# Key scores of a whole batch in one pass from block-transposed pages, in one inference step of a hybrid decoder

## The chip, the cores and the metric

One core of one Trainium2 chip runs the whole step as one program. The metric is the device time of one execution in microseconds, the median of several runs; lower is better. All matrix multiplications run on TensorE (PE in the profile; PEld is its weight load). VectorE is DVE, ScalarE is ACT, GpSimd is POOL, and SP is the engine that issues nearly all DMAs.

## The reference, cut to what matters

Eight samples decode 4 tokens each (DEC_BATCH 8, DEC_SEQ 4, together NS = 32 rows), beside a prompt of 256 tokens, so every dense product has 288 columns. Per sample there are 8 heads of 128 dimensions and a paged cache of 8 pages of 128 keys and values. Each query keeps 3 of 4 past blocks of 256 keys (by the mean key) and its own block:

```python
u = sigmoid(g_m) * (h_m @ W['w_proj_m']) + sigmoid(g_a) * (h_a @ W['w_proj_a'])
x = x + u @ W['w_out']
# h_a, for the samples:
gate = einsum('bthd,bnhd->bthn', q, mean_of_block(k))     # top 3 of 4 past blocks
s = einsum('bthd,bthnkd->bthnk', q, k_gathered) - slope * dist   # ALiBi
out = einsum('bthnk,bthnkd->bthd', softmax(s), v_gathered)
```

g_m and g_a are two gates of 2048 outputs each from the same normed input xn (columns W_GM and W_GA of `w_in`).

## The kernel before, in words

**Dense products.** A dense product is a row of tiles of 128 outputs. Weights arrive in slices of 256 outputs (2048 KB) in one of three slots `raw[0..2]`. ACT rounds a half of a slice to `w_hi` (`hi`, line 690), DVE takes the rest as `w_lo` (`lo`, line 1131), and PE runs 48 matmuls of 288 columns for a tile (`tile` = `tile_hi`, lines 1867 and 1868, then `tile_lo`, line 1875); `half_tile` (lines 2138 to 2142) is the same with 8 instead of 16 steps, 24 matmuls. There are two `w_hi`/`w_lo` pairs and two PSUM banks for results. `p_gm` is the gate g_m with w_proj_m (the latter from its own buffer `w_pm_raw`), `p_ga` is g_a with w_proj_a.

**The attention of the samples.** `d_batch(b)` runs for b = 0..7. On each engine it is a hand-written order, held together by semaphores. Slots 1 and 2 hold the 8 pages of a batch as a ring of four pieces `ring(r)`, two pages each (512 KB a page). On PE one batch is: the first tile of g_m; `rows_t` of the batch before; then page by page 8 transposes of 128x128 (line 1883) into PSUM, copied to SBUF by ACT (line 898, even pages) or DVE (line 1457, odd pages), and 8 products with the padded queries `qpad` of the page before (line 1879); the second tile of g_m; a half tile of w_proj_m; the transposes of P; a half tile; and the products of P with the value pages. The four groups of 32 PSUM rows hold two heads each. As soon as a piece of the ring is read by PE, the count `kv_read[r]` lets SP load value pages into it (`pages`, lines 500 to 504), and after the value products the next batch's keys.

**Softmax.** DVE works on 128 rows x 1056 columns: block sums, the choice of blocks, ALiBi, the maximum (lines 1462 to 1479); ACT takes exponents (line 928); DVE scales by the reciprocal sum (line 1484).

**Order on SP.** In the loop over batches: g_m slice b+1, value pages of b, w_proj_m slice b+1, key pages of b+1. SP waits in order, so whatever stands behind a wait waits too.

**After the batches** `ga_body` runs 8 times: two tiles of g_a and two half tiles of w_proj_a, with the gate's reciprocal (line 1432) and the sum into `x_u` (lines 1519, 1522) on DVE. Then w_out begins.

**Ahead of the batches** the attention of the prompt ends (`mo_body(4, ..)`); the first tile of g_m and the first key pages are loaded meanwhile.

Of the kernel before, what the change touches and what calls it, by code (L numbers as in the profile page):

```python
# [38 lines left out]
UNIT = KT * 256  # L39
CONST = dict(ident=128, cadd=384, cdist=384, sadd=32, tri=128, tris=32, lastp=128, lasts=32,  # L40
# [4 lines left out]
def constants():  # L45
# [28 lines left out]
    r = np.arange(NS)  # L74
    h, t = r // TS, r % TS
    dec = np.full((NS, PAST + OWN + NS), NEG, np.float32)
    dec[:, :PAST] = -slope[h][:, None] * (PAST + t[:, None] - np.arange(PAST)[None])
    own = np.arange(TS)[None]
    dec[:, PAST + OWN:PAST + NS] = np.where(own <= t[:, None], -slope[h][:, None] * (t[:, None] - own), NEG)
    return blob, np.tile(dec, (GROUPS, 1))  # L80
# [86 lines left out]
def build(nc, a, o):  # L167
# [9 lines left out]
    p_ga = Phase(plan, 8, [two] * 2, 4, 4, (0, 1))  # L177
# [14 lines left out]
    with ctx:  # L192
# [16 lines left out]
        raw = [put(f"raw{s}", [P, UNIT]) for s in range(SLOTS)]  # L209
# [70 lines left out]
        top[0] += 3 * 4 * 2 * NT  # L280
        pX, pXT = put("a_P", [P, 2, 384]), put("a_PT", [P, 2, 384])
# [3 lines left out]


        dtab = put("d_table", [P, PAST + OWN + NS])
        ptab = put("d_pages", [1, NB * PAGES], I32)
        moba_end = top[0]
        top[0] = s0 + 4 * (2 * H * NS + H * P)  # L290
        KTb = [put(f"d_KT{n}", [P, 4, P]) for n in range(2)]
        qpad = put("d_qpad", [P, H * (NS + TS)])
        gs, geq, pen = put("d_gate", [P, BLOCKS]), put("d_eq", [P, BLOCKS]), put("d_pen", [P, BLOCKS])
        dmn, dmx, dsum = put("d_min", [P, 1]), put("d_max", [P, 1]), put("d_sum", [P, 1])
        dp_at = top[0]
        DP = put("d_P", [P, PAST + NS])
        KTb2 = [at(f"d_KT2{n}", [P, 4, P], dp_at + n * 4 * 4 * P) for n in range(2)]
        PT = at("d_PT", [P, PAGES, P], dp_at)
        PTown = put("d_PT_own", [NS, P])
        hrow = put("d_hrow", [P, 2 * P])  # L300
        hsd = put("d_h", [P, H, NS])
        assert top[0] <= s0 + 4 * KT * NT
        top[0] = s0 + 4 * KT * NT
        pm_w = put("w_pm_raw", [P, H * 256])
        assert top[0] <= moba_end - 4 * (PAST + OWN + NS) - 4 * NB * PAGES


        U = at("x_um", [P, KT, NT], xT_at)
# [60 lines left out]
        def sems(prefix, names):  # L369
# [24 lines left out]
        (a_s1, a_x, a_p, a_pn, a_ptr, a_ptc, a_pv, a_tmp, a_hi, a_lo, a_ktr, a_kc, a_vtr, a_vc, a_ks, a_vs, a_vcp) = sems(  # L394
            "a_", "scores x_ready p_ready p_scaled p_transposed pt_copied pv tmp_ready h_hi h_lo k_transposed k_copied "
            "v_transposed v_copied k_stored v_stored v_sample_copied")
        (d_tab, d_pg, d_q, d_tr, d_ss, d_kta, d_ktd, d_sc, d_sm, d_p, d_pn, d_ptr, d_ptc, d_pv, d_va, d_ht, d_h,
         d_hi, d_lo) = sems("d_", "table_in pages_in q_ready k_transposed scores_done k_copied_even k_copied_odd scores_of_batch "
            "exponents_ready p_ready p_scaled p_transposed pt_copied pv "
            "h_rows h_transposed h_ready h_hi h_lo")  # L400
        x_u, x_uhi, x_ulo, x_out, x_back = sems("x_", "u_ready u_hi u_lo stored loaded_again")
        kv_landed = [sem(f"pages_landed{r}") for r in range(4)]
        kv_read = [sem(f"pages_read{r}") for r in range(4)]
# [10 lines left out]
        y_ms, y_ln, y_r0, y_r = range(1, 5)  # L414
        block = ctx.enter_context(nc.Block())
# [25 lines left out]
        def pa_src(j):  # L441
            return src256(p_ga.slot(1), j)[:, 0:H]
# [6 lines left out]
        def _(sp):  # L449
# [33 lines left out]
            sp.dma_start(dtab[:], a["dec"]).then_inc(d_tab, 16)  # L483
# [14 lines left out]
            def pages(b, r, cache, read_before):  # L498

                hold(sp, kv_read[r], read_before)  # L500
                for n in range(2):
# [4 lines left out]
            for r in range(4):  # L506
                sp.wait_ge(slot_read[1 + r // 2], ring_free[1 + r // 2])
                pages(0, r, a["cache_k"], 0)
# [5 lines left out]
            with sp.Fori(0, NB - 1) as b:  # L514
                gm_load(b + 1)
                for r in range(4):
                    pages(b, r, a["cache_v"], b * 2 + 1)
# [608 lines left out]
        def _(dve):  # L1126
# [318 lines left out]
            def d_batch(b, first):  # L1445
# [4 lines left out]
                if not first:  # L1450
                    rows_in(b)
# [985 lines left out]
```

## Time and profile before

| what | value |
|---|---|
| runs | 2094.08, 2093.78, 2090.11 us; median 2093.78 |
| span of the profiled execution | 2090.8 us |
| median less that span | 3.0 us |
| PE busy | 2025.4 us (97%) |
| DVE, ACT busy | 1236.5 us (59%), 778.0 us (37%) |
| DMA moved | 384.82 MB, mean 184 GB/s |

The profiled execution has no time of its own beside its span; the runs' times differ from that span by -0.7 to +3.3 us. A line of the profile gives start, duration, engine, line of the code, operation and operands. A matmul of fp32 data shows as two matmul records, so eight products of a page show as x16. Records of PE overlap, so what a piece of work costs is read from the start of its first record to the start of the next piece.

### The profile page before, as it was taken

How to read it: one execution, taken by the hardware profiler on the slowest of the kernel's cores; microseconds unless marked ns; L12 is line 12 of the kernel's file. 1: busy time of each engine (PE TensorE's matmuls, PEld its weight loads, DVE VectorE, ACT ScalarE, POOL GpSimd, SP SyncE). 2: the span in 40 equal slices, each digit the busy share in tenths (PEclk: the TensorE clock that was granted, in tenths of full speed). 3: DMA queues.
4: the chain of work that ended last, by engine and by line, in shares of the span. 5: the costliest groups of instructions: out<-in, count | busy, mean ns of one | idle time of the engine just before them, and what ended most of it. 6: DMA issues, size and time to landing. Idle time of an engine off the chain costs nothing.

```text
span 2090.8 us, 40528 instructions
## 1 busy us (share of the span) xinstructions
PE 2025.4 (97%) x16322; PEld 1940.8 (93%) x16322; DVE 1236.5 (59%) x1500; ACT 778.0 (37%) x951; POOL 174.4 (8%) x195
## 2 busy tenths in 40 slices
PE   6999999999999999999999989999999999999997
PEld 6988989998888889999998789999999999999997
DVE  6365456444655756666665586666644566666444
ACT  4243334344333333333443443333333333333333
POOL 4010101110000000000830050000000000000000
PEclk8999999999999999999999999999999999999998
DMA  8435636454888785656464634555455554544552
GB/s 269 149 94 161 203 112 195 137 185 163 300 296 323 283 310 196 192 179 213 144 214 155 212 121 161 163 168 169 142 168 164 190 162 160 160 160 155 167 166 100
DMA packets 305637, 384.82 MB, mean 184 GB/s; under 512 B 6162, under 2 KB 278834, under 8 KB 304770
## 3 DMA queue, kind: packets, MB, share of 16 engines
q1 hardware_dynamic: 300178, 365.62, 52.8%
q0 software_dynamic: 4896, 18.13, 2.8%
q8 instruction: 50, 0.82, 0.2%
q10 hardware_dynamic: 496, 0.11, 0.0%
q14 instruction: 17, 0.14, 0.0%
HBM read 370.96 MB, written 12.88 MB: 184 GB/s over the span
## 4 chain that ended last, share of the span: by engine, by line
PE 88%; DVE 3%; ACT 3%; DMA 2%; POOL 2%; issue 1%; ACTq 0%; DVEq 0%; SPq 0%; POOLq 0%
PE bank L1867 20%; PE bank L1868 19%; PE bank L1875 19%; PE bank L1879 6%; PE bank L1883 5%; PE bank L2378 5%; PE bank L2377 4%; PE bank L2382 4%; DMA raw<-w_in_dram 2%; ACT w_hi L690 2%; PE bank L2138 1%; PE bank L2139 1%; PE bank L2142 1%; DVE w_lo L1131 1%; POOL f_sum L653 1%
## 5 line engine op out<-in xcount | busy, mean ns | idle before, releaser
L1131 DVE TENSOR_TENSOR w_lo<-raw,w_hi 128x2048 fp32r<-128x2048 f32 (+2 forms) x289 | 608.7, 2109 | 475.6 <-ACT w_hi L690 468.5
L1867 PE MATMUL bank<-xn_hi,w_hi 128*128 128x288 f32 x3120 | 850.7, 300 | 16.4 <-DVE xn_lo L1579 5.6
L1868 PE MATMUL bank<-xn_lo,w_hi 128*128 128x288 f32 x3120 | 844.2, 297 | 0.0
L690 ACT ACTIVATE w_hi<-raw 128x2048 fp32r<-128x2048 f32 (+2 forms) x289 | 504.2, 1746 | 671.0 <-PE bank L1875 453.2
L1867 PEld LDWEIGHTS bank<-xn_hi,w_hi 128*128 128x128 f32 x3120 | 590.8, 189 | 28.4 <-issue 12.8
L1868 PEld LDWEIGHTS bank<-xn_lo,w_hi 128*128 128x128 f32 x3120 | 590.3, 189 | 0.1
L1875 PE MATMUL bank<-xn_hi,w_lo 128*128 128x288 f32 x3120 | 446.7, 296 | 2.5 <-DVE w_lo L1131 2.5
L1875 PEld LDWEIGHTS bank<-xn_hi,w_lo 128*128 128x128 f32 x3120 | 426.0, 189 | 2.7 <-DVE w_lo L1131 2.7
L2377 PE MATMUL bank<-f_hi,w_hi 128*128 128x288 f32 x704 | 191.4, 296 | 0.0
L2378 PE MATMUL bank<-f_lo,w_hi 128*128 128x288 f32 x704 | 190.9, 297 | 0.0
L2377 PEld LDWEIGHTS bank<-f_hi,w_hi 128*128 128x128 f32 x704 | 132.5, 188 | 0.1
L2378 PEld LDWEIGHTS bank<-f_lo,w_hi 128*128 128x128 f32 x704 | 132.5, 188 | 0.0
L2382 PE MATMUL bank<-f_hi,w_lo 128*128 128x288 f32 x704 | 103.1, 294 | 0.0
L2382 PEld LDWEIGHTS bank<-f_hi,w_lo 128*128 128x128 f32 x704 | 96.4, 188 | 0.0
L1741 DVE RECIPROCAL f_e<-f_e 128x288 f32<-128x288 f32 x44 | 85.9, 1953 | 1.5
L1883 PE MATMUL bank<-consts,raw 128*128 128x128 f32 x608 | 81.8, 278 | 0.9 <-DVE d_qpad L1446 0.9
L1883 PEld LDWEIGHTS bank<-consts,raw 128*128 128x128 f32 x608 | 65.6, 140 | 13.4 <-issue 12.3
L1457 DVE COPY d_KT<-bank 128x512 f32<-128x512 f32 x64 | 41.2, 686 | 53.0 <-PE bank L1883 53.0
L898 ACT ACTIVATE d_KT<-bank 128x512 f32<-128x512 f32 x64 | 34.7, 594 | 94.1 <-PE bank L1883 94.1
L1432 DVE RECIPROCAL x_gates<-x_gates 128x288 f32<-128x288 f32 (+1 forms) x24 | 61.3, 2554 | 0.8
L675 POOL DMA_DIRECT2D y_gain<-norm_final_dram x1 | 0.6, 582 | 699.3 <-PE bank L1875 699.3
L1750 DVE TENSOR_TENSOR f_a<-f_g,bank 128x288 f32<-128x288 f32 x44 | 20.0, 454 | 50.8 <-PE bank L1875 41.2
(424 smaller groups left out, 1884.8 us busy)
## 6 DMA issues: line engine op xcount, KB each, us to landing
raw<-w_in_dram SPq DMA_DIRECT2D x44, 2048.0 KB, 9.1
raw<-w_ffn_gate_dram SPq DMA_DIRECT2D x22, 2048.0 KB, 8.1
raw<-w_ffn_up_dram SPq DMA_DIRECT2D x22, 2048.0 KB, 8.0
raw<-w_ffn_down_dram SPq DMA_DIRECT2D x32, 1408.0 KB, 6.6
raw<-cache_k_dram SPq DMA_DIRECT2D x64, 512.0 KB, 4.9
raw<-cache_v_dram SPq DMA_DIRECT2D x64, 512.0 KB, 7.1
raw<-w_out_dram SPq DMA_DIRECT2D x8, 2048.0 KB, 8.5
w_pm_raw<-w_proj_m_dram SPq DMA_DIRECT2D x8, 1024.0 KB, 5.3
```

Of the source, the lines that this page charges most:

```text
L690: nc.scalar.activation(like(wh[ph.half(c)], src), src, ACT.Copy).then_inc(hi_ready, 1)
L1131: nc.vector.tensor_tensor(like(wl[ph.half(c)], src), src, like(wh[ph.half(c)], src).bitcast(F32), ALU.subtract).then_inc(slot_read[ph.slot ...
L1432: dc.run(nc.vector.reciprocal(sg[:, t:t + n, :], sg[:, t:t + n, :]))
L1741: dc.run(nc.vector.reciprocal(fe[:, t, :], fe[:, t, :]))
L1867: mm(out, wh[half][:, k, :], rh[:, k, 0:n], start=k == 0, stop=False)
L1868: mm(out, wh[half][:, k, :], rl[:, k, 0:n], start=False, stop=False)
L1875: last = mm(out, wl[half][:, k, :], rh[:, k, 0:n], start=False, stop=k == KT - 1)
L1879: return mm(out, lhsT, rhs, start=start, stop=stop)
L1883: return nc.tensor.transpose(out, src, ident[0:n, 0:n])
L2377: mm(out, wh[half][:, k, :], fah[:, kk, :], start=kk == 0, stop=False)
L2378: mm(out, wh[half][:, k, :], fal[:, kk, :], start=False, stop=False)
L2382: last = mm(out, wl[half][:, k, :], fah[:, kk, :], start=False, stop=kk == FH - 1)
```

## The change

**Keys.** DVE transposes each of the four pieces of the ring in place, in blocks of 32x32 (`k_blocks`, one instruction of 128x2048 each), instead of PE's transposes and the copies out of PSUM. Pieces 0 and 1 of the next batch stand at the end of a batch in DVE's order, behind `um` (or the last gate's `gate_sig`); pieces 2 and 3 at the beginning.

**Scores.** Queries stand in a block pattern `W`, which POOL fills (`q_blocks`, 8 small copies a batch) from a copy of the queries in every group of 32 partitions (`qrep`, made once by 16 products on PE and two copies on ACT). The scores of a batch are 32 products of 256 columns over all pages (`scores`), and 8 of 32 columns for the own block. One row now holds a quarter of the keys of a query: 256 + 32 columns instead of 1024 + 32; DVE gathers block sums and maxima over the four rows with two small 32x32 transposes.

**The ring** is handed back as a whole: `kv_read` is one count, raised once after all scores and once after all value products. A value page no longer goes to all 128 partitions but to 32 of them, 4 rows of 4 KB in each.

**Tiles.** Batches 0 to 3 (`first_half`) carry two g_m iterations each (4 tiles, 4 half tiles), batches 4 to 7 (`second_half`) two g_a iterations (`p_gg`, 4 tiles), whose gates are kept in `gates`. w_proj_a runs afterwards as 16 half tiles (`p_pa`).

**Row sums.** The reciprocal of the sums is applied to the result rows (`rows_out`) instead of to P; sums of the four rows of a query come from one product with `gather`.

```diff
+            def k_blocks(b, r):
+                dve.wait_ge(kv_landed[r], b * 64 + 32)
+                nc.vector.transpose(ring(r), ring(r)).then_inc(d_kt, 1)
@@ SP
+            def k_pages(b):
+                for r in range(4):
+                    hold(sp, kv_read, b * 2)
+                    ...
+            def v_pages(b):
+                for r in range(4):
+                    hold(sp, kv_read, b * 2 + 1)
+                    for n in range(2):
+                        at_ = (2 * r + n) % 4 * 32
+                        sp.dma_start(raw[1 + r // 2][at_:at_ + 32, :].rearrange("r (i c) -> r i c", i=4),
+                                     a["cache_v"][0, ds(page_of(b, r, n), 1)].rearrange("a (i r) h d -> r (a i) (h d)", i=4)).then_inc(kv_landed[r], 16)
+            for s in (1, 2):
+                sp.wait_ge(slot_read[s], ring_free[s])
+            k_pages(0)
+            def first_half(b, last):
+                gm_load(b * 2 + 1)
+                v_pages(b)
+                pm_load(b * 2 + 1)
+                gm_load(b * 2 + 2)
+                k_pages(b + 1)
+                pm_load(b * 2 + 2)
+            def second_half(b, last):
+                gg_load(b * 2 + (1 - NB))
+                v_pages(b)
+                if not last:
+                    gg_load(b * 2 + (2 - NB))
+                    k_pages(b + 1)
@@ DVE
+            def first_half(b, last):
+                k_blocks(b, 2)
+                k_blocks(b, 3)
+                gm_lo(i0, 1)
+                gm_sig(i0, 0)
+                softmax(b)
+                ...
+                um(i1, 0)
+                gm_lo(b * 2 + 2, 0)
+                um(i1, 1)
+                k_blocks(b + 1, 0)
+                k_blocks(b + 1, 1)
+            def second_half(b, last):
+                ...
+                gg_lo(b * 2 + (2 - NB), 0)
+                gg_sig(i1, 1)
+                k_blocks(b + 1, 0)
+                k_blocks(b + 1, 1)
@@ PE
+            def scores(b):
+                pe.wait_ge(d_q, b * 4 + 4)
+                pe.wait_ge(d_kt, b * 4 + 4)
+                for z in range(2):
+                    for j in range(4):
+                        for m in range(GROUPS):
+                            h = 4 * z + m
+                            last = one(B[7][m * NS:(m + 1) * NS, 0:SCOLS].rearrange("p (n r) -> p n r", n=PAGES),
+                                       W[:, (4 * h + j) * NS:(4 * h + j + 1) * NS],
+                                       keys[:, :, h * DH + 32 * j:h * DH + 32 * j + 32], start=z == 0 and j == 0, stop=z == 1 and j == 3)
+                last.then_inc(kv_read, 1)
+                ...
+            def attended(ph, b, i0, i1, between):
+                scores(b)
+                tile(ph, i0, 0, 1, 1)
+                between(i0)
+                tile_hi(ph, i1, 0, 0, 0)
+                p_transposes(b)
+                tile_lo(ph, i1, 0, 0, 0)
+                values(b)
+                tile_hi(ph, i1, 0, 1, 1)
+                rows_t(b)
+                tile_lo(ph, i1, 0, 1, 1)
+                between(i1)
```

`between` is the two half tiles of w_proj_m in the first four batches and nothing in the last four. After `attended` comes the first tile of the next iteration.

## Rows read from the trace of the kernel before

**Rows 1.** Stretches: width, busy of PE, PEld, DVE, ACT, POOL, clock, DMA share, GB/s.

```profile
540.00:800.00 260.00, 256.80 (x2992) 223.00 (x2985) 158.20 (x226) 90.36 (x136) 0.00 (x0) 1.00 0.85 307
812.00:964.00 152.00, 151.82 (x1140) 151.59 (x1139) 100.98 (x94) 53.67 (x52) 3.79 (x7) 1.00 0.58 182
```

**Rows 2.** Timeline of PE in one batch: start us, us, line, operation, operands, count.

```profile
581.57 0.40 PE L1867 MATMUL bank<-xn_hi,w_hi 128*128 128x288 f32 x1
...
588.28 1.91 PE L1883 MATMUL bank<-consts,raw 128*128 128x128 f32 x16
...
601.29 0.31 PE L1879 MATMUL bank<-a_ks,d_qpad 128*32 128x32 f32 x16
601.53 0.40 PE L1867 MATMUL bank<-xn_hi,w_hi 128*128 128x288 f32 x1
...
608.03 0.29 PE L2138 MATMUL bank<-hm_hi,w_hi 128*128 128x288 f32 x1
...
611.23 1.14 PE L1883 MATMUL bank<-consts,d_P 128*128 128x128 f32 x9
...
615.52 3.66 PE L1879 MATMUL bank<-raw,d_PT 128*32 128x256 f32 x64
619.11 0.64 PE L1879 MATMUL bank<-a_Vs,d_PT_own 32*32 32x256 f32 x8
619.68 0.40 PE L1867 MATMUL bank<-xn_hi,w_hi 128*128 128x288 f32 x1
```

**Rows 3.** Timeline of PE at the end of w_proj_a: two half tiles.

```profile
957.99 0.29 PE L2138 MATMUL bank<-ha_hi,w_hi 128*128 128x288 f32 x1
...
961.19 0.29 PE L2138 MATMUL bank<-ha_hi,w_hi 128*128 128x288 f32 x1
```

**Rows 4.** Groups of DVE by shape: count, then busy us, mean ns, idle before.

```profile
L1131 DVE TENSOR_TENSOR w_lo<-raw,w_hi 128x2048 fp32r<-128x2048 f32 x209 | 485.0, 2324 | 282.9 <-ACT w_hi L690 275.9 <-DMA out_n_prompt_dram<-m_noutP 3.8 <-DMA xT<-x_transposed 2.4
L1432 DVE RECIPROCAL x_gates<-x_gates 128x288 f32<-128x288 f32 x16 | 31.3, 1954 | 0.6
L1653 DVE TENSOR_REDUCE c_max<-c_P 128x8 f32<-128x2048 f32 x1 | 2.3, 2280 | 0.0
```

**Rows 5.** DMA issues by line: count, KB each, median us to landing.

```profile
raw<-w_ffn_up_dram SPq DMA_DIRECT2D x22, 2048.0 KB, 8.0
raw<-cache_k_dram SPq DMA_DIRECT2D x64, 512.0 KB, 4.9
w_pm_raw<-w_proj_m_dram SPq DMA_DIRECT2D x8, 1024.0 KB, 5.3
```

**Rows 6.** Timeline of SP: the eight key pages of one batch.

```profile
579.40 8.88 SPq L503 DMA_DIRECT2D raw<-cache_k_dram  x8
```

**Rows 7.** Stretches while x_s_rows (32 partitions, 256 KB) loads, and while 128 partitions load.

```profile
6.00:7.00 1.00, 0.00 (x0) 0.00 (x0) 0.00 (x0) 0.00 (x0) 0.00 (x0) 1.00 0.78 161
8.00:9.00 1.00, 1.00 (x6) 1.00 (x5) 0.00 (x0) 0.06 (x1) 0.00 (x0) 1.00 1.07 436
```

**Rows 8.** Timeline ahead of the first batch: key pages, DVE, ACT, PE.

```profile
491.06 3.61 SPq L503 DMA_DIRECT2D raw<-cache_k_dram  x4
...
505.20 2.29 DVE L1131 TENSOR_TENSOR w_lo<-raw,w_hi 128x2048 fp32r<-128x2048 f32 x1
508.91 0.69 DVE L1398 COPY a_tmp<-bank 128x512 f32<-128x512 f32 x1 [1.43 <-PE bank L1879]
...
510.17 1.90 ACT L690 ACTIVATE w_hi<-raw 128x2048 fp32r<-128x2048 f32 x1
...
511.89 1.97 PE L1883 MATMUL bank<-consts,raw 128*128 128x128 f32 x16 [0.90 <-DVE d_qpad L1446]
```

**Rows 9.** Hand-over to w_out: PE's timeline over the first tile's second part.

```profile
972.37 0.53 PE L1867 MATMUL bank<-xn_hi,w_hi 128*128 128x288 f32 x1 [2.58 <-DVE xn_lo L1540]
...
977.17 0.29 PE L1867 MATMUL bank<-xn_hi,w_hi 128*128 128x288 f32 x1
```

**Rows 10.** Stretch of 1 us within that tile, columns as in rows 1.

```profile
973.00:974.00 1.00, 1.00 (x6) 1.00 (x6) 0.00 (x0) 0.00 (x0) 0.00 (x0) 0.50 0.81 321
```

## What I expect, and why

> **What bounds the kernel now.** I first read the stretches [rows 1]: over the batches (540 to 800) PE is busy for 256.8 of 260 us, over the gate g_a with w_proj_a for 151.8 of 152 us, at full clock. So PE's work is the bound in both parts, and removing PE work there pays. The second thing in the same rows is that the DMA is already at a share of 0.85 (307 GB/s) over the batches and only at 0.58 afterwards. Then I read PE's timeline of one batch [rows 2]: it recurs after 38.1 us (581.57 to 619.68). A tile takes 6.5 us (601.53 to 608.03), a half tile 3.2 us [rows 3], so dense work is 2 x 6.5 + 2 x 3.2 = 19.4 us and attention 18.7 us, of which 13.25 us are the key transposes and scores (588.28 to 601.53) and 4.2 us the value products (615.52 to 619.68). Last I read DVE [rows 4] and the transfers [rows 5 to 7], because the new kernel leans on both.
>
> **What PE saves.** The 64 key transposes of a batch go, and 64 score products of 128 columns become 32 of 256. The nearest row is the value products: 32 products of the same form, four row groups side by side, take 3.6 us (615.52 to 619.11) [rows 2]. With 0.2 us for the own block (601.29 to 601.53) the scores cost 3.8 us. Value products stay at 4.2 us; the remaining small transposes and the sum product I put at 0.6 us. Attention is then 8.6 instead of 18.7 us, 10 us less a batch and 81 us in all. Dense work is the same in number, only dealt otherwise: two iterations of g_m to each of the first four batches, two of g_a to each of the last four, w_proj_a behind. If PE stayed the bound, the time would fall by 81 us. The rest of this part says why I think it does not stay so.
>
> **Transposes on DVE.** Each of the four pieces is one instruction of 128 x 2048 elements. The trace shows no DVE transpose; the nearest rows of that size take 2.28 and 2.32 us [rows 4]. I take 2.3 us, 9.2 us a batch. The bounds are half of it, 1.15 us, if a form with one source runs two elements a step, and double, 4.6 us, if 4-byte data takes two passes. I keep the row's value since two different operations agree on it. The Trainium skill (Vector Engine (DVE) Microarchitecture Reference, section 3.8) says of the transpose mode that it is "Pipelined to sustain one element per cycle per lane", which no run here shows yet and which would rule out the upper bound.
>
> Where these 9.2 us stand matters more than their length. In DVE's order all four stand behind the last DVE step of the old batch: pieces 0 and 1 at its end, 2 and 3 at the beginning of the next. And `scores` waits for all four. PE has only one tile, 6.5 us, to do meanwhile.
>
> **The value pages.** They now go to 32 partitions each. One transfer of the old kernel does so, x_s_rows at the very start. While it is under way the DMA moves 161 GB/s at a share of 0.78, which is 206 GB/s for a full share; a 128-partition load next to it moves 436 at 1.07, which is 407 [rows 7]. So a packet to 32 partitions takes about twice as long. A key page to 128 partitions costs 8.88 / 7 = 1.27 us in a row of eight [rows 6]; a value page then costs 1.27 x 407 / 206 = 2.5 us, and eight of them 20 us. The lower bound is 1.27 us a page, if that early stretch was slow for another reason (its share was below 1), that is 10.2 us for eight. I take 2.5 us, because the ratio is measured on the same kind of transfer. The Trainium skill (SBUF — State Buffer, section "Door 1: The DMA port swizzle") gives the reason: partitions 0 to 31 reach 8 of 16 ports, 218 GB/s at best. By that figure eight pages take 19.2 us and the sum below would be 6 us lower; the trace's 206 agrees with it.
>
> **The ring as a whole.** Keys and values share the same space. Before, piece after piece changed hands while PE worked [rows 2]; now values start only after the last score product and keys only after the last value product, and each set stands on SP behind a weight slice. So transfers, transposes and products of a batch are in series, with only the dense tiles beside them. I follow one batch from the start of its scores (t = 0).
>
> First half: DVE splits the second half of the slice in slot 0 (2.3 us); SP then issues the next slice at about 2.5, which lands 8.0 us later [rows 5], at 10.5. The value pages are issued at 3.8, flow behind it and end at 10.5 + 20 = 30.5. PE has 3.8 (scores) + 6.5 + 6.4 + 6.5 + 0.6 = 23.8 us of work before the values, so it waits 6.7 us. Then values to 34.7, a tile with the row transposes to 41.4, two half tiles to 47.8, the next tile to 54.3. On DVE the step before the transposes is `um` behind the split of the next slice's first half: ACT gets its `w_hi` free at 44.6 and takes 1.9 us [rows 8], DVE 2.3, `um` 0.5, so 49.3; four transposes end at 58.5. The keys are there by then: free ring at 34.2, but behind the values a w_proj_m slice (2.7 us, the difference of 8.0 and 5.3 [rows 5]) and a g_m slice (5.4 us), so from 38.6, eight pages to 48.8. PE waits 4.2 us and the period is 58.5 us.
>
> Second half: no half tiles, so PE reaches the values at 3.8 + 6.5, waits for the slice and its rounding (10.5 + 1.9 = 12.4), and is ready at 12.4 + 6.5 + 0.6 = 19.5; the values come at 30.5, a wait of 11 us. Values to 34.7, tile to 41.4. Now the last gate's exponent, addition and reciprocal (1.95 us [rows 4]), about 2.9 us together, then 9.2: the period is 53.5 us, and PE, done with its next tile at 47.9, waits 5.6 us.
>
> The last batch has no next keys: 41.4, then about 3 us until the samples' rows are split, then 16 half tiles of 3.2 us, 51.2: together 95.6 us.
>
> Start: key pages now wait for slots 1 and 2 both, free at 491.06 [rows 8]; eight issues (8.9 us) and 4.9 us to land [rows 5, 6] give 504.9. DVE is at its slice until 507.5, does two transposes to 512.1 ahead of the prompt's last copy (508.91 before), about 2.4 us for that tail, and two more: scores begin at 519.1 instead of the first key work at 511.9.
>
> **Covered and priced at nothing:** POOL's 8 query copies a batch have the 50 us from one batch's scores to the next; the 16 products for `qrep` fall where PE now waits for its first keys; the shorter exponents and the row sums lie beside tiles. Without cover each would cost a microsecond or two a batch.
>
> **Sum.** 519.1 + 4 x 58.5 + 3 x 53.5 + 95.6 = 1009.2, against 961.19 + 3.2 = 964.4 for the end of w_proj_a before [rows 3]: 44.8 us later. The hand-over to w_out is some 2 us shorter, because no gate stands ahead of the last sum on DVE: +43. The clock comes on top. In that hand-over PE waited 2.58 us, and afterwards ran at a granted clock of 0.50, which is 1.2 GHz [rows 9, 10]: 24 matmuls took 4.8 us (972.37 to 977.17) instead of 24 x 6.5 / 48 = 3.25, so 1.55 us were lost. There are 15 waits longer than that one (8 for values, 7 for keys), so 0 to 23 us; I take two thirds, 15 us. Together +58 us on the profiled execution (span 2090.8), and the same on the median, which lies 3 us above: 2093.8 + 58 = 2152 us. With the clock's bounds and a quarter of a microsecond either way a page (8 x 2 us) this case spans 2120 to 2182.
>
> **Rivals.**
> Value pages at full rate (1.27 us a page). The early stretch of [rows 7] was part of the program's start, so its half rate may not carry over. Then values land at 20.7: the first half is bound by PE's 23.8 and the transposes, period 51.8, the second half 43.7, the last part 85.8: 519.1 + 207.2 + 131.1 + 85.8 = 943.2, 21 us earlier; with the hand-over and 7 us for the clock -16, 2078 us (faster). The sign turns at about 1.9 us a page.
> Pages to different partitions partly overlap (1.9 us a page): landing at 25.7, sum 970.8, with the hand-over and 15 us of clock 2113 us.
> Transposes at 4.6 us: 9.2 us more in seven periods and at the start, 74 us, 2226 us. At 1.15 us: 37 us less, 2117 us.
> Nothing waits: PE alone, 81 us off and 2 of the hand-over, 2011 us. Against it: the transfers alone need 20 + 10.2 + 2 x 5.4 = 41 us a batch in the second half, where PE has 8.6 + 4 x 6.5 = 34.6.
>
> **How the numbers follow.** Forecast 0.65; full rate 0.11; partial overlap 0.10; slow transposes 0.08; fast transposes 0.04; nothing waits 0.02. Leaving out full rate, slow transposes and nothing waits leaves 0.79; the range is 2100 to 2190. Faster by over 0.2% (about what a measurement here tells from no change) has full rate and nothing waits, 0.13; within 0.2% I give 0.02, from the edge of partial overlap; slower 0.85.
>
> **What would show it.** DVE's transposes at 2.3 us. Value pages with some 20 us from first issue to last landing, at about 200 GB/s and a full DMA share. PE idle ahead of the first value product by 6 to 7 us in batches 0 to 3 and about 11 us in 4 to 7, released by the pages' DMA; idle ahead of the scores by 4 to 6 us, released by the transposes. Periods near 58 and 53 us. Clock at 0.50 after these waits. If value pages land 10 us after the slice, the forecast is wrong and the sign with it.

## The result, and the profile after

The changed kernel takes 2149.1 us (median; 2146.0 to 2149.6), the kernel before 2092.6 us beside it: a ratio of 1.0259, with a 95% interval of 1.0242 to 1.0276. The profiled execution has a span of 2147.5 us, 56.7 more than that of before. So the change made the kernel slower, by about what was forecast (2152).

PE has less to do and waits for more. First the page's line of busy time, then PE's waits (engine, operand and line waited at, what released it; us in total, times, longest us), both of the kernel after:

```profile
PE 1990.3 (93%) x15298; PEld 1890.9 (88%) x15298; DVE 1249.5 (58%) x1500; ACT 736.8 (34%) x889; POOL 189.6 (9%) x261
```

```profile
PE bank L2043 <- DMA raw<-cache_v_dram: 45.2, 11, 7.9
PE bank L2043 <- DVE raw L1501: 42.3, 8, 7.4
PE bank L2031 <- ACT w_hi L756: 11.4, 7, 5.3
```

L2043 is the line of all small products, so the first row is the value products that wait for their pages, the second the scores that wait for DVE's transposes. Neither is among the batches of before [rows 1, 2], where PE was busy for 256.8 of 260 us. Together they are 87.5 us of idle time against 35 us of busy time that PE lost (2025.4 before, 1990.3 now).

The operations themselves, from the groups by shape (count, busy us, mean ns, idle before). They answer [rows 2, 4]:

```profile
L1501 DVE STREAM_TRANSPOSE raw<-raw 128x2048 f32<-128x2048 f32 x32 | 71.2, 2279 | 0.7 <-DVE d_stat L1660 0.2
L2043 PE MATMUL bank<-raw,d_q_blocks 128*32 128x256 f32 x512 | 44.7, 525 | 42.3 <-DVE raw L1501 42.3
L2043 PE MATMUL bank<-raw,d_PT 128*8 128x256 f32 x512 | 40.5, 471 | 45.2 <-DMA raw<-cache_v_dram 45.2
```

A transpose takes 2.28 us. The scores take 44.7 us in eight batches, 5.6 us each.

Where the waits fall is in PE's timeline (start, us; in brackets the idle time before and its releaser). One batch of the first half, then one of the second:

```profile
583.60 6.19 PE L2043 MATMUL bank<-raw,d_q_blocks 128*32 128x256 f32 x64 [4.36 <-DVE raw L1501]
...
609.72 1.91 PE L2043 MATMUL bank<-raw,d_PT 128*8 128x256 f32 x32
614.11 1.91 PE L2043 MATMUL bank<-raw,d_PT 128*8 128x256 f32 x32 [2.47 <-DMA raw<-cache_v_dram]
...
813.49 5.60 PE L2043 MATMUL bank<-raw,d_q_blocks 128*32 128x256 f32 x64 [5.86 <-DVE raw L1501]
...
844.19 3.60 PE L2043 MATMUL bank<-raw,d_PT 128*8 128x256 f32 x32 [7.94 <-DMA raw<-cache_v_dram]
...
867.61 5.84 PE L2043 MATMUL bank<-raw,d_q_blocks 128*32 128x256 f32 x64 [5.86 <-DVE raw L1501]
```

The last value page comes 30.5 us after the scores began in the first half (614.11 - 583.60) and 30.7 us after in the second (844.19 - 813.49); over all batches it is 30.2 to 32.3 us in the first half and 30.5 to 34.1 in the second, the batch that opens each half being the latest. From one batch's scores to the next's (its period) it is 62.5, 57.0, 58.3 and 57.5 us in the first half, 57.1, 54.1 and 55.7 us in the second.

SP's timeline of the same batch, and stretches of it (width, busy of PE, PEld, DVE, ACT, POOL, clock, DMA share, GB/s):

```profile
585.85 0.39 SPq L475 DMA_DIRECT2D raw<-w_in_dram  x1
590.71 8.60 SPq L531 DMA_DIRECT2D raw<-cache_v_dram  x8
...
616.92 8.89 SPq L523 DMA_DIRECT2D raw<-cache_k_dram  x8
...
642.79 0.39 SPq L475 DMA_DIRECT2D raw<-w_in_dram  x1
```

```profile
584.00:588.00 4.00, 4.00 (x44) 2.18 (x40) 3.79 (x3) 0.00 (x0) 0.00 (x0) 0.50 0.21 43
...
594.00:598.00 4.00, 4.00 (x32) 4.00 (x32) 1.49 (x4) 1.45 (x3) 0.00 (x0) 1.00 1.03 209
...
606.00:610.00 4.00, 4.00 (x38) 3.71 (x41) 1.36 (x2) 0.68 (x4) 0.00 (x0) 1.00 1.04 220
...
622.00:626.00 4.00, 4.00 (x32) 4.00 (x31) 1.21 (x2) 1.36 (x2) 0.00 (x0) 1.00 1.03 406
```

In the stretches shown, value pages move at 209 and 220 GB/s with a full DMA share, key pages at 406. SP issues either kind in the same 8.6 to 8.9 us, as before [rows 6], but the value pages take until 614. The first stretch shows the clock at 0.50 (1.2 GHz) in the scores, behind PE's wait.

DVE behind the gate of a second-half batch, in the timeline:

```profile
856.48 1.95 DVE L1529 RECIPROCAL x_all_gates<-x_all_gates  x1
858.57 8.89 DVE L1501 STREAM_TRANSPOSE raw<-raw 128x2048 f32<-128x2048 f32 x4
867.39 2.25 DVE L1228 TENSOR_TENSOR w_lo<-raw,w_hi 128x2048 fp32r<-128x2048 f32 x1
```

All four transposes run without a gap between the last gate step and the next split. The keys have landed; DVE is what the scores wait for.

### The profile page after: what moved, and what is told of

It reads as the page before. It is cut to its first block, busy times and chain, and to the rows that moved or that the text cites. A ratio compares the mean times of both kernels' runs of the same rounds, so it can differ in the third digit from the quotient of the medians.

```text
span 2147.5 us, 38391 instructions
## 1 busy us (share of the span) xinstructions
PE 1990.3 (93%) x15298; PEld 1890.9 (88%) x15298; DVE 1249.5 (58%) x1500; ACT 736.8 (34%) x889; POOL 189.6 (9%) x261
## 4 chain that ended last, share of the span: by engine, by line
PE 75%; DMA 8%; DVE 6%; issue 3%; ACT 3%; SPq 3%; POOL 1%; ACTq 0%; DVEq 0%; POOLq 0%
PE bank L2031 17%; PE bank L2032 16%; PE bank L2039 16%; PE bank L2043 7%; DMA raw<-cache_v_dram 6%; PE bank L2564 4%; PE bank L2563 4%; PE bank L2568 4%; DVE raw L1501 2%; PE bank L2047 2%; SPq L517 1%; DVE w_lo L1228 1%; ACT w_hi L756 1%; DMA raw<-w_in_dram 1%; SPq L531 1%
## 5 line engine op out<-in xcount | busy, mean ns | idle before, releaser
L2043 PE MATMUL bank<-raw,d_q_blocks 128*32 128x256 f32 x512 | 44.7, 525 | 42.3 <-DVE raw L1501 42.3
L2043 PE MATMUL bank<-raw,d_PT 128*8 128x256 f32 x512 | 40.5, 471 | 45.2 <-DMA raw<-cache_v_dram 45.2
L2043 PEld LDWEIGHTS bank<-raw,d_q_blocks 128*32 128x32 f32 x512 | 23.3, 150 | 61.8 <-issue 58.4
L2043 PEld LDWEIGHTS bank<-raw,d_PT 128*8 128x8 f32 x512 | 14.9, 103 | 66.1 <-issue 59.9
L1501 DVE STREAM_TRANSPOSE raw<-raw 128x2048 f32<-128x2048 f32 x32 | 71.2, 2279 | 0.7 <-DVE d_stat L1660 0.2
L1551 DVE TENSOR_TENSOR w_lo<-w_pm_raw,w_hi 128x1024 fp32r<-128x1024 f32 x16 | 19.6, 1225 | 63.1 <-ACT w_hi L971 63.1
## 6 DMA issues: line engine op xcount, KB each, us to landing
raw<-cache_v_dram SPq DMA_DIRECT2D x64, 512.0 KB, 12.1
w_pm_raw<-w_proj_m_dram SPq DMA_DIRECT2D x8, 1024.0 KB, 13.5
```

The lines of the kernel that those rows point to most:

```text
L1501: nc.vector.transpose(ring(r), ring(r)).then_inc(d_kt, 1)
L2043: return mm(out, lhsT, rhs, start=start, stop=stop)
```

## The experiments

Theory: value pages are slow because of the partitions they land on; transposes cost because of where they stand on DVE; both are links of one series, and the clock falls behind each wait. Rivals: another reason for the slow pages, the ring's hand-over as a whole, or one wait that only takes the other's place.

**Value pages on other partitions.** Each page still lands on 32 partitions, but on every fourth. So that the exponents fit, DVE writes them in the order (row, page), and PE transposes every second column.

```diff
-                        at_ = (2 * r + n) % 4 * 32
-                        sp.dma_start(raw[1 + r // 2][at_:at_ + 32, :]...
-                                     a["cache_v"][0, ds(page_of(b, r, n), 1)]...
+                        at_ = (2 * r + n) % 4
+                        sp.dma_start(raw[1 + r // 2][at_:P:4, :]...
+                                     a["cache_v"][0, ds(v_page_of(b, 2 * at_ + r // 2), 1)]...
...
-                    tr(B[3][:, q * P:(q + 1) * P], DP[:, q * P:(q + 1) * P])
+                    tr(B[3][:, q * P:(q + 1) * P], DP[:, q:SCOLS:2])
```

> Every value page still lands on 32 partitions, but on every fourth one (4r + n//2) instead of 32 neighbours; the exponents' columns are written in the order that fits. Theory 1, the value pages are slow because 32 neighbouring partitions sit behind half of the paths into the memory (the changed kernel's windows show 205 to 237 GB/s in that load, 402 to 412 GB/s in the key pages over 128 partitions): the eight pages then land at the rate at which SP issues them, about 1.25 us a page, some 10 us in place of 19; the 45 us that PE waits for value pages fall to under 8; the 42 us of waits for the transposes stay or grow a little, since the same work stands on DVE behind a shorter stretch of PE; the time is 2149 - 40 to 45, less up to 10 us of clock: 2094 to 2112. Theory 2, it is the number of partitions (32) or the form of the transfer, and not which ones: nothing changes, 2149, and the wait for value pages stays near 45 us.

Measured: 2088.1 us, ratio to before 0.9965 (0.995 to 0.9981). Its waits on PE, a stretch in its load of value pages, and the issues of value pages (count, KB each, median us to landing), which took 12.1 us in the changed kernel:

```profile
PE bank L2049 <- DVE raw L1504: 44.1, 8, 7.4
...
PE bank L2049 <- DMA raw<-cache_v_dram: 5.3, 4, 1.9
```

```profile
587.00:591.00 4.00, 4.00 (x33) 4.00 (x32) 1.95 (x3) 1.87 (x4) 0.00 (x0) 1.00 0.97 336
```

```profile
raw<-cache_v_dram SPq DMA_DIRECT2D x64, 512.0 KB, 5.4
```

Theory 1's mechanism holds: the same number of partitions, spread out, brings 336 GB/s, and the wait falls from 45 to 5 us. That is still less than the 406 of key pages to 128 partitions; what holds it there was not tried. The change gave 61 us, 6 to 24 more than expected. Beside the wait for pages, PE's wait for rounded slices fell from 11.4 to 4.2 us, and the value products, which now mostly follow without a wait, take 29.9 us in all instead of 40.5.

**Another order of the pages.** The pages land where they did, only issued so that two that follow each other lie 64 partitions apart.

```diff
-                        at_ = (2 * r + n) % 4 * 32
+                        at_ = (r % 2 + 2 * n) * 32
...
-                                     a["cache_v"][0, ds(page_of(b, r, n), 1)]...
+                                     a["cache_v"][0, ds(page_of(b, r - r % 2, r % 2 + 2 * n), 1)]...
```

> The value pages land where they landed in the changed kernel (32 neighbouring partitions each), but SP issues them in another order: the quarters of the partitions in the order 0, 2, 1, 3 instead of 0, 1, 2, 3. In the changed kernel SP issues a page every 1.23 us and each takes longer to land, so pages overlap. Theory 1, neighbouring quarters share one half of the paths and the far ones the other half, and transfers of two pages do run side by side: with the new order two pages in flight draw on both halves, the load goes at 300 to 400 GB/s and the waits for value pages fall from 45 us to under 20, the time to 2090 to 2125. Theory 2, the transfers work page by page, so that at any time all of them sit on one quarter: still 205 to 237 GB/s and 2149 (2143 to 2153). [...]

Measured: 2135.7 us, ratio 1.0206 (1.0173 to 1.024). A stretch in its load of value pages:

```profile
592.00:596.00 4.00, 4.00 (x32) 4.00 (x31) 3.34 (x3) 2.65 (x4) 0.00 (x0) 1.00 1.02 226
```

Still about half rate; the waits for value pages fell to 35.5 us only. So the order is worth 13 us, less than theory 1 asks for and more than theory 2. At this rate pages hardly run side by side; what the 13 us are (an overlap where one page follows another, perhaps) was not tried.

**Small transposes.** Only the first 32 columns of each piece.

```diff
-                nc.vector.transpose(ring(r), ring(r)).then_inc(d_kt, 1)
+                nc.vector.transpose(ring(r)[:, 0:32], ring(r)[:, 0:32]).then_inc(d_kt, 1)
```

> Left out: all but the first 32 columns of each of the four transposes of a batch's keys, so the scores are those of other data; the waits and their order stay. Theory 1, the transposes' own duration on DVE behind its last step is what the first matmul of the scores waits for (8 waits, 42 us): the waits fall to what is left of the keys' landing, under 12 us in all, and the clock after them comes back, so 2149 - 30 to 45: 2104 to 2119. Theory 2, the wait is for the landing of the key pages, since the ring comes back as a whole only after the value products, and the transposes only run behind it: over 25 of the 42 us stay, 2130 or more.

Measured: 2095.1 us, ratio 1.0014 (1.0 to 1.0028). PE's wait for transposes, and DVE ahead of the scores that begin at 571.56:

```profile
PE bank L2043 <- DVE raw L1501: 4.4, 3, 1.9
```

```profile
566.99 0.48 DVE L1501 STREAM_TRANSPOSE raw<-raw 128x32 f32<-128x32 f32 x4
567.39 2.25 DVE L1228 TENSOR_TENSOR w_lo<-raw,w_hi 128x2048 fp32r<-128x2048 f32 x1
```

The keys' landing is not the limit (theory 2 falls). But the gain is 54 us, more than the 42 us of waits and more than theory 1's range. Two things come with it: the split behind the transposes comes earlier as well, and the scores, behind no long wait now, take 3.66 us a batch instead of 5.0 to 6.6. How the gain divides between them was not separated; what an earlier split sets going, the next two runs show.

**Transposes earlier on DVE.** Same work, queued among DVE's steps as the keys land.

```diff
             def first_half(b, last):
-                k_blocks(b, 2)
-                k_blocks(b, 3)
                 gm_lo(i0, 1)
...
                 pm_lo(i1, 0)
-                pm_lo(i1, 1)
-                gm_sig(i1, 1)
                 rows_in(b)
+                k_blocks(b + 1, 0)
+                pm_lo(i1, 1)
                 um(i1, 0)
+                k_blocks(b + 1, 1)
...
+                k_blocks(b + 1, 2)
+                k_blocks(b + 1, 3)
+                gm_sig(i1, 1)
                 um(i1, 1)
-                k_blocks(b + 1, 0)
-                k_blocks(b + 1, 1)
```

(In the second half likewise: piece 0 behind `rows_in`, then the split, then pieces 1 to 3.)

> The same transposes, but queued on DVE between the steps of the batch before as its keys land, not behind the last of them; the value pages stay as they are. Theory 1, it is the place in DVE's queue that costs: the 42 us of waits for transposes fall to under 12 us (the second half has 13 us of PE work between the value products and the scores, against about 10 us of landing and one transpose behind it), and the waits for value pages stay near 45 us: 2104 to 2119, as with the small transposes. Theory 2, DVE's other steps (gate sigmoids, weight splits) move back by as much and make PE wait for them instead: 2135 to 2155, with the wait under another name (weight halves, evacuated banks).

Measured: 2144.9 us, ratio 1.0252 (1.0226 to 1.0279): not told apart from the changed kernel, though the waits for transposes fell from 42.3 to 22.0 us. Theory 1's time was missed; theory 2 has the time right, and the wait did come back under other names:

```profile
PE bank L2044 <- DMA raw<-cache_v_dram: 49.8, 9, 7.8
...
PE bank L2032 <- ACT w_hi L756: 21.7, 8, 6.8
```

In the first half it moved to the value pages (14.1 to 25.1 us over the four batches), which theory 2 did not name; in the second it moved to the rounded slices (8.5 to 18.7 us), which it did. Rows of the first half on PE, SP and DVE, where the scores began at 575.79 and at 635.20:

```profile
609.08 3.60 PE L2044 MATMUL bank<-raw,d_PT 128*8 128x256 f32 x32 [7.07 <-DMA raw<-cache_v_dram]
```

```profile
581.00 0.39 SPq L475 DMA_DIRECT2D raw<-w_in_dram  x1
582.43 9.17 SPq L531 DMA_DIRECT2D raw<-cache_v_dram  x8
...
640.38 0.39 SPq L475 DMA_DIRECT2D raw<-w_in_dram  x1
```

```profile
637.46 0.46 DVE L1540 TENSOR_TENSOR x_um<-bank,x_gates 128x288 f32 x1 [0.16 <-DVE x_gates L1529]
637.87 2.29 DVE L1228 TENSOR_TENSOR w_lo<-raw,w_hi 128x2048 fp32r<-128x2048 f32 x1
```

From the slice's issue to the last value page it is 28.1 us (581.00 to 609.08), as in the changed kernel (585.85 to 614.11: 28.3). From there back to the next slice's issue it is 31.3 us, where the changed kernel has 28.7: a gate step and an update now stand on DVE between the transposes and the split that frees slot 0 (till 640.16). So PE's key wait lay beside this loop in the first half. That was a guess at this point, and the next run tested it.

**The same, with the split ahead of gate step and update.**

```diff
             def first_half(b, last):
-                gm_lo(i0, 1)
                 gm_sig(i0, 0)
...
                 k_blocks(b + 1, 3)
+                if not last:
+                    gm_lo(b * 2 + 2, 1)
                 gm_sig(i1, 1)
```

> The kernel with the early transposes (2144.9 us), and in the first half one more DVE step moved: the split of the slice's second half stands right behind the fourth transpose instead of behind a gate step and an update, some 2.7 us earlier. In the trace of the early transposes the keys no longer held PE up there, but the wait for value pages had grown from 2.5 to 7 us a batch, and the next slice, ahead of the value pages on SP's queue, is issued 5.2 us after the scores begin (635.20 to 640.38) where the changed kernel issues it 2.2 us after (640.55 to 642.79). Theory 1, a first-half period runs from the slice's issue over the last value page (28 us, whatever stands between) and back over DVE to the next slice's issue, so that PE's waits only show where it comes early: an earlier split takes some 2.7 us off each of three or four periods, 2132 to 2139. Theory 2, the early transposes lose to something else (transfers that share the rate): no change, 2142 to 2148.

Measured: 2132.0 us, ratio 1.0173 (1.0138 to 1.0208), at the lower edge of theory 1's range. Its slices and value products:

```profile
576.41 0.39 SPq L475 DMA_DIRECT2D raw<-w_in_dram  x1
...
631.42 0.39 SPq L475 DMA_DIRECT2D raw<-w_in_dram  x1
```

```profile
604.06 2.82 PE L2046 MATMUL bank<-raw,d_PT 128*8 128x256 f32 x32 [3.13 <-DMA raw<-cache_v_dram]
```

Slice to last page 27.7 us, back to the next slice 27.4. The loop is slice, pages, PE and DVE, split, slice, and one DVE step moved within it takes 13 us off the kernel, 9 of them in the four first-half periods of the traces (231.2 to 222.1 us together).

**The ring in halves.** Slot 1's half goes back to SP after the first half of the value products.

```diff
-                    hold(sp, kv_read, b * 2)
+                    hold(sp, kv_read[r // 2], b * 2)
...
-                last.then_inc(kv_read, 1)
+                    last.then_inc(kv_read[q], 1)
```

> The changed kernel, with the ring handed back in two halves after the value products (the key pages of slot 1 may start when the first half of the value products is through, about 2 us earlier in the first half, 2 to 8 us earlier where PE waits between the halves), all else the same. Theory 1, the keys have long landed when DVE comes to transpose them (its last step before is the update behind PE's last tile), so the hand-over as a whole costs nothing here: 2149 (2143 to 2153). Theory 2, the hand-over as a whole is a part of the series and earlier keys shorten every period: 2 to 4 us a batch, 2117 to 2135. Below nothing: key pages that start earlier share the transfers with value pages still under way, which would make the waits for value pages grow, 2150 to 2160.

Measured: 2145.1 us, ratio 1.0245 (1.022 to 1.0271), not told apart from the changed kernel. The wait for transposes is the same to the tenth:

```profile
PE bank L2043 <- DVE raw L1501: 42.3, 8, 7.4
```

The hand-over as a whole costs nothing while DVE comes to the keys so late.

**Both terms at once:** pages on every fourth partition and transposes earlier.

> Both edits: value pages on every fourth partition and the transposes among DVE's earlier steps. If the two terms are separate, as the prediction's sum has them, their gains add: 2149 - 87 less 10 to 20 us of clock, 2042 to 2062, which is faster than the kernel before (2093). If they share one cause (whichever of the two waits is removed, the other grows, because the ring is handed back as a whole and its fill is in series with the work), the gain is that of the better of the two alone: 2090 to 2110.

Measured: 2071.6 us, ratio 0.99 (0.9875 to 0.9926). The two terms neither add in full (2042 to 2062) nor share one cause (2090 to 2110). Early transposes gave 4 us with slow pages and 17 us with fast ones, where the pages no longer hold the period: the first half's periods are now 48.6 to 50.2 us, with at most 1.4 us of waits on PE in each. In the second half 4.2 to 5.8 us of key wait and 2.7 to 4.9 us of slice wait a batch are left. Two scores of the first half and a slice wait of the second:

```profile
568.27 3.66 PE L2050 MATMUL bank<-raw,d_q_blocks 128*32 128x256 f32 x64
...
616.90 3.66 PE L2050 MATMUL bank<-raw,d_q_blocks 128*32 128x256 f32 x64
...
824.18 0.61 PE L2038 MATMUL bank<-xn_hi,w_hi 128*128 128x288 f32 x1 [2.66 <-ACT w_hi L759]
```

**Useless matmuls where PE waits,** ahead of the scores and between the halves of the value products, to keep the clock up. The part ahead of the scores:

```diff
+            def warm(n):
+                for k in range(n):
+                    one(B[7][:, 0:NT], xh[:, 0, 0:P], xh[:, 0, :])
...
                 pe.wait_ge(d_q, b * 4 + 4)
+                warm(n)
                 pe.wait_ge(d_kt, b * 4 + 4)
```

> The changed kernel, with matmuls of no use (128x288, the form of the dense tiles, into the bank that the scores overwrite next) put where PE waits: 30 or 34 ahead of the scores, 12 or 50 between the two halves of the value products, about 0.13 us each, so less than the waits. Nothing is made faster by them but the clock. Theory 1, the granted clock of 0.50 after these waits follows PE's idleness: the scores then take 3.7 to 4.0 us instead of 5.0 to 6.6 (8 x 1.9 = 15 us) and the second half's value products 1.9 instead of 3.6 us (4 x 1.7 = 7 us); all of them lie on the path, so 2149 - 22: 2120 to 2135. Theory 2, the slow scores have another reason (the transposed keys, the four row groups): nothing changes, 2149, or a little more where the useless matmuls overrun a wait.

Measured: 2146.4 us, ratio 1.0235 (1.0208 to 1.0263), not told apart from the changed kernel. Yet the scores did get faster:

```profile
584.88 3.66 PE L2043 MATMUL bank<-raw,d_q_blocks 128*32 128x256 f32 x64 [0.34 <-DVE raw L1501]
615.46 3.19 PE L2043 MATMUL bank<-raw,d_PT 128*8 128x256 f32 x32 [3.29 <-DMA raw<-cache_v_dram]
...
820.40 3.66 PE L2043 MATMUL bank<-raw,d_q_blocks 128*32 128x256 f32 x64 [1.30 <-DVE raw L1501]
...
850.80 1.91 PE L2043 MATMUL bank<-raw,d_PT 128*8 128x256 f32 x32 [0.27 <-DMA raw<-cache_v_dram]
...
872.25 3.66 PE L2043 MATMUL bank<-raw,d_q_blocks 128*32 128x256 f32 x64 [1.31 <-DVE raw L1501]
```

All eight take 3.66 us instead of 5.0 to 6.6. So the low clock does follow PE's idleness, and theory 2 of that run falls. But theory 1's price falls as well, since the scores are not on the path: the last page still comes 30.6 us after the scores' start in the first half (615.46 - 584.88) and 30.4 us after in the second (850.80 - 820.40). Scores lie beside slice and pages, and their length does not matter. The second half's three periods did fall by 2.3 to 3.7 us (54.5, 51.9, 52.0), behind the last page: its value products take 1.91 us instead of 3.60, and the next scores start 21.5 us after it (872.25 - 850.80) instead of 23.4 (867.61 - 844.19).

Against that three first-half periods grew, two of them clearly (64.3, 58.2 and 64.7 us, from 62.5, 57.0 and 57.5). In the last of them the slice was issued only 2.3 us ahead of the value pages (5.3 in the changed kernel), and the last page came 31.8 us after the slice's issue. But the two batches before had the same 2.3 us, and their pages came after 28.2 and 28.1 us. So why these pages were late stays open.

**The same matmuls where value pages are fast,** ahead of the scores only.

> The kernel with value pages on every fourth partition (2088 us), plus the useless matmuls ahead of the scores (30 in the first half, 36 in the second), none between the value products. There the scores take 5.4 to 7 us at the low clock in all eight batches. Theory 1, in the changed kernel the scores' loss to the clock was free because the slow value pages, which queue behind a slice issued during the scores, set the period; where value pages are fast the path goes through the scores, and full clock gives 2.7 us in each of eight batches: 2064 to 2075. Theory 2, the transfers or DVE hide the scores' length here too: 2083 to 2090.

Measured: 2075.5 us, ratio 0.9915 (0.9899 to 0.9932), 12.6 us less than without them.

```profile
572.22 3.66 PE L2049 MATMUL bank<-raw,d_q_blocks 128*32 128x256 f32 x64 [0.34 <-DVE raw L1504]
623.91 3.66 PE L2049 MATMUL bank<-raw,d_q_blocks 128*32 128x256 f32 x64 [0.34 <-DVE raw L1504]
```

The first half's periods fell from 54.5 to 51.7 us, the whole 2.7 us of the scores; the second half's only by about 1. That is theory 1 in the first half, and half a microsecond above its range because the second half gains less than it has: what the clock costs depends on whether PE is on the path.

**Towards a better kernel.** On top of both terms: the ring in halves, the first batch's keys transposed piece by piece during the last prompt pair, and in the second half the next slice's second split ahead of DVE's last gate step.

```diff
                 if last:
                     pa_lo(0, 0)
                 else:
-                    k_blocks(b + 1, 0)
                     gg_lo(b * 2 + (2 - NB), 0)
-                    k_blocks(b + 1, 1)
-                    k_blocks(b + 1, 2)
-                    k_blocks(b + 1, 3)
+                    for r in range(4):
+                        k_blocks(b + 1, r)
+                    gg_lo(b * 2 + (2 - NB), 1)
                 gg_sig(i1, 1)
```

> Built on the kernel with both edits (2071.6 us): the ring in two halves, the first batch's keys transposed piece by piece while the last prompt pair is still under way (its scores waited 7.2 us there), and in the second half both halves of the next slice split ahead of DVE's last gate step, so that the next slice starts about 4 us earlier. There PE waited 4.2 us for keys and 2.7 to 4.9 us for slices in each of three or four batches. If those waits were bound by DVE's order, about 6 us go at the start and 3 to 5 us in each of three batches: 2046 to 2060. If they are bound by the transfers (two slices, eight key and eight value pages a batch, about 31 us of a 46 us period at the full rate), only the start's 6 us go: 2063 to 2069.

Measured: 2053.4 us, ratio 0.98 (0.9778 to 0.9822). Then one transpose ahead of the slice's first split,

```diff
+                    k_blocks(b + 1, 0)
                     gg_lo(b * 2 + (2 - NB), 0)
-                    for r in range(4):
+                    for r in range(1, 4):
                         k_blocks(b + 1, r)
```

> The best kernel so far (2053 us) with one DVE step moved in the second half: the first transpose ahead of the split of the next slice instead of behind it. There DVE stood idle from 779.3 to 788.8 us for that slice (5 us of it with the first key pages landed, by the trace of the batch), so each of three waits of 4.1 to 4.6 us ahead of the scores should lose 2.2 us: 2043 to 2048. If the key pages land no earlier than the slice (both share the transfers), nothing changes: 2051 to 2056.

and then 14 useless matmuls ahead of the second half's scores on top:

> As the run with the transpose moved, plus 14 useless matmuls (1.9 us) ahead of the scores of the second half, where the remaining wait is about 2.3 us. If the clock still falls behind a wait of that size, the scores there go from about 6 to 3.7 us in three batches and the time falls by another 4 to 7 us: 2037 to 2044. If the shorter wait no longer lowers the clock, no change against the run without them, or 1 to 2 us more where they overrun the wait.

Measured: 2052.5 us, ratio 0.981 (0.9794 to 0.9826), and 2054.4 us, ratio 0.9813 (0.9789 to 0.9838). Neither changes anything. DVE of the first of them, second half:

```profile
785.59 2.31 DVE L1506 STREAM_TRANSPOSE raw<-raw 128x2048 f32<-128x2048 f32 x1 [1.05 <-DMA raw<-cache_k_dram]
787.82 2.25 DVE L1231 TENSOR_TENSOR w_lo<-raw,w_hi 128x2048 fp32r<-128x2048 f32 x1
789.99 6.69 DVE L1506 STREAM_TRANSPOSE raw<-raw 128x2048 f32<-128x2048 f32 x3
```

Here the first transpose itself waits for its pages, and the split follows at once, so the first pages land no earlier than the slice and nothing was to be gained between them. In the second of them the scores behind a wait of 2.4 us still ran at the low clock (5.3 us; a granted clock of 0.51). All three are about 2% faster than the kernel before: the idea of the change pays once pages, transposes and splits stand where the loop does not run through them.

## Why the prediction was right

**The sizes of the operations** held. A transpose was put at 2.3 us [rows 4] and takes 2.28, so neither 1.15 nor 4.6 us applies. Value pages were put at 206 GB/s from the one transfer to 32 partitions [rows 7], and go at 209 to 220. The rival in which that early stretch was slow only because it was the start is out. The first run adds what the rows of before could not show: for the most part it is which partitions, and not how many. This is what the Trainium skill says (SBUF — State Buffer, section "Door 1: The DMA port swizzle"): partitions 0 to 31, or any such quarter, reach half of the ports, and by its mapping partitions in steps of four reach all of them. By the same section the issue order 0, 2, 1, 3 alternates between the two halves; that order brought 226 GB/s, so no run here shows two pages in different halves adding up their rates.

**The series** held: last page predicted 30.5 us after the scores' start, measured 30.2 to 31.2 in most batches, but 32.3 and 34.1 in the two that open a half; key wait predicted 4.2 and 5.6, measured 4.36 and 5.86. The first half's wait for value pages was put at 6.7 us and is 2.5 to 3.3 (5.5 in the first batch), because PE gets there later: the scores run at the low clock, and half of the value products are done before the wait. The second half's was put at 11 and is 6.6 to 8.6 (0.56 + 7.94 in one batch), for the same two reasons. As waits beside a fixed arrival they were free to shrink.

**The sum.** The end of w_proj_a was put at 1009.2 us without the clock, and is at 1022.4. The parts: scores of the first batch at 521.1 for 519.1; four first-half periods of 235.2 us together for 234; three in the second half of 167.0 for 160.5; the last part 99.0 for 95.6. The 235.2 is in part luck: one period of 62.5 us, which the series does not explain, and three of 57.0 to 58.3 stand for four of 58.5. The hand-over to w_out shrank by 1.5 us for the 2 predicted [rows 9]. So the series was short by 13 us, and the clock's 15 us stood for that.

**The clock's term** is the step whose reasoning failed in part. It counted 1.55 us for each wait, two thirds of them on the path, wherever they lay. The scores alone lose more (44.7 us for 29.3 at 3.66 us each), but they lie beside slice and pages, and in the first half full clock brought nothing; in the second half, where the series came out 6.5 us longer than its sum, full clock took off 8.5, behind the last page. The last part lost to the clock too, in its first half tile:

```profile
968.28 0.61 PE L2309 MATMUL bank<-ha_hi,w_hi 128*128 128x288 f32 x1 [3.36 <-DVE ha_lo L1676]
...
974.21 0.42 PE L2309 MATMUL bank<-ha_hi,w_hi 128*128 128x288 f32 x1
```

The first half tile takes 5.93 us, at a granted clock of 0.50, where 3.2 was the price: 2.7 of the 3.4 us that this part came out longer. So the clock can stand for most of the 13 us, but by waits at other places than two thirds of all; that 15 came so near is in part luck. Over the whole kernel, giving the clock back was worth 2.7 us, within the uncertainty, because first-half periods grew.

**The rivals' prices.** Value pages at full rate were put at 2078 us, 7 of it for the clock; with pages spread (336 GB/s, not the 407 of that rival) the kernel takes 2088, and 2075.5 with the clock kept up. The first half's period without the clock was put at 51.8 and is 51.7. The transposes' price was put at 37 us for 1.15 us each, which carried on to 2.3 us makes 74; leaving nearly all of them out gave 54, probably because below that the loop over slice and pages sets the period (PE's waits for value pages stayed at 45.2 us). Of "the ring as a whole" the series between values and next keys is right, but handing the ring back in halves is worth nothing here. Three of the prediction's own sums are off, none of which the forecast rests on: its bounds for the case give 2121 to 2176 us, not 2120 to 2182; transposes at 1.15 us give 2115, not 2117; and the sign does not turn at 1.9 us a page, for which its next line has 2113 us, but, by its sum with 7 to 15 us for the clock, at an estimated 1.5 to 1.7.

**What PE saves** was put at 81 us. In the kernel of 2052.5 us PE is busy for 1961.5 us, 64 less than before; it gains 41 of them. The other 17 of the 81 were not separated; a part is scores at the low clock, 4.9 to 6.4 us instead of 3.66 in three batches of its second half.

## What to carry to other kernels

When a buffer is reused in series, look for the loop that returns to the same transfer's issue, and price a change by what it does to that loop: a wait seen on PE may lie beside it, and removing it then mostly lengthens others. A transfer's rate depends on which partitions it lands on, so choose the layout of a gather so that its rows are spread, even if the operands that meet it must be permuted. On an in-order engine the step that frees the next load's buffer goes ahead of steps that nobody waits for.

## What the runs showed of the hardware

Thirty-two partitions took data at 209 to 220 GB/s as neighbours and at 336 GB/s as every fourth, 128 partitions at 406. What was queued behind a slow transfer landed later too: a w_proj_m slice landed 13.5 us after its issue in the changed kernel, 7.9 us with spread pages and 5.3 us before [rows 5]. SP's eight issues took 10.9 us to every fourth partition, against 8.6 to neighbours. The scores' products (32 columns of stationary data, four row groups side by side) took 3.66 us at full clock and 5.0 to 6.6 us behind the waits of the changed kernel, where the granted clock of the stretch shown was 0.50.
